# Retention: a chunk's output transposes in the bank of that output

### What is the reference?

```python
proj = h @ w_qkvg                      # q, k, v, g
o_f, s_f = retention_chunkwise(q, k, v, log_gamma[0], s0_fwd, False)
o_b, s_b = retention_chunkwise(flip(q), flip(k), flip(v), log_gamma[1], s0_bwd, True)
o = o_f + flip(o_b)
mu = mean(o, -1); var = mean(square(o - mu), -1)
o = (o - mu) * rsqrt(var + EPS) * gn_w
out = (silu(g) * o) @ w_o
```

### What does the change do?

`rc3` no longer takes the next bank of the `core` ring: it writes its transposes into the bank that `rc1` of the same chunk used (4 or 5). It doesn't call `take` there; it still waits for `RON`, which ScalarE signals when it has read that bank and written the normalised output. The bank's last reader is then VectorE's gate product (`RGV`), which the next `rc1` in that bank waits for. The `core` ring has one use less in every chunk, so the banks of the steps behind it change too.

```diff
@@ make_plan
         elif e[0] == "rc3":
-            add(*e, core.next(), now["o", e[1:]])
+            add(*e, now["b", e[1:]][0], now["o", e[1:]])
@@ pe_program
             elif kind == "rc3":
                 h, c, bk, o_ = a
                 pb = ps[:, bk, :].bitcast(BF16)
-                take(bk)
                 pe.wait_ge(RON, (h, c))
```

### What did one profiled run look like?

How to read it: one execution, slowest core, us unless ns; L and a number is a source line. 1 busy time by engine, 2 the same in 40 slices (tenths; PEclk the granted TensorE clock), 3 DMA queues, 4 the chain that set the end, 5 groups by cost and what they waited for, 6 DMA issues and landing times.

```text
span 1302.7 us, 22041 instructions; the slowest of 8 cores (1299.6 to 1302.7 us)
## 1 busy us (share of the span) xinstructions
PE 1209.4 (93%) x7510; PEld 634.2 (49%) x7510; DVE 739.2 (57%) x1257; ACT 545.0 (42%) x829; POOL 228.8 (18%) x308
## 2 busy tenths in 40 slices
PE   1678899999999999999999999999999999999996
PEld 0234466654444444444456666665444444444444
DVE  3266333347566557655675546374675566655657
ACT  1467888847411221122564645454662211122133
POOL 3145100014000000000324232323420000000022
PEclk9989999999999999999999999999999999999998
DMA  9951744410774446566221423324237233231104
GB/s 177 226 102 33 116 80 67 74 26 12 153 117 78 66 66 102 94 98 98 33 33 19 97 41 74 68 47 78 53 66 120 47 61 49 49 65 33 33 16 179
DMA packets 20700, 99.19 MB, mean 76 GB/s; under 512 B 3184, under 2 KB 6256, under 8 KB 10992
## 3 DMA queue, kind: packets, MB, share of 16 engines
q0 software_dynamic: 11696, 75.01, 35.7%
q1 hardware_dynamic: 8896, 22.77, 5.3%
HBM read 161.24 MB, written 11.53 MB: 133 GB/s over the span
## 4 chain that ended last, share of the span: by engine, by line
PE 82%; DVE 5%; DMA 4%; ACT 4%; issue 3%; POOL 0%; DVEq 0%; ACTq 0%; SPq 0%; POOLq 0%
PE ps L970 26%; PE ps L982 20%; PE ps L943 11%; PE ps L996 6%; PE ps L906 4%; PE ps L883 3%; DMA xT<-xin 2%; PE ps L1010 2%; PE ps L1022 2%; DMA wsl<-wqkv 2%; PE ps L834 2%; DVE xT L1362 2%; ACT arena L1115 1%; DVE arena L1354 1%; ACT hT L1115 1%
## 5 line engine op out<-in xcount | busy, mean ns | idle before, releaser
L1115 ACT ACTIVATE arena<-ps 128x512 f32<-128x512 f32 (+1 forms) x328 | 248.9, 772 | 475.0 <-PE ps L970 431.1
L970 PE MATMUL ps<-hT,wsl 128*128 128x512 bf16 x1536 | 337.7, 379 | 0.0
L1362 DVE SCALAR_TENSOR_TENSOR xT<-ps,modT,xT 128x512 f32<-128x512 f32 (+1 forms) x392 | 284.1, 737 | 83.1 <-PE ps L943 53.0
L982 PE MATMUL ps<-arena,wsl 128*128 128x512 bf16 x1152 | 256.7, 378 | 0.0
L1354 DVE TENSOR_TENSOR arena<-arena 128x512 bf16<-128x512 f32 x192 | 131.8, 692 | 194.1 <-ACT arena L1115 194.1
L970 PEld LDWEIGHTS ps<-hT,wsl 128*128 128x128 bf16 x1536 | 148.2, 98 | 178.5
L982 PEld LDWEIGHTS ps<-arena,wsl 128*128 128x128 bf16 x1152 | 106.7, 97 | 126.9
L943 PE MATMUL ps<-arena,wsl 128*128 128x512 bf16 (+1 forms) x640 | 129.3, 361 | 0.0
L789 PE MATMUL ps<-scT,wsl 128*128 128x2 bf16 x640 | 104.3, 165 | 0.0
L1679 POOL DMA_DIRECT2D wsl<-w x32 | 17.1, 533 | 437.3 <-PE ps L970 173.9
L943 PEld LDWEIGHTS ps<-arena,wsl 128*128 128x128 bf16 x640 | 63.1, 99 | 61.5 <-issue 1.2
(11 more groups left out here) (132 smaller groups left out, 1194.4 us busy)
## 6 DMA issues: line engine op xcount, KB each, us to landing
wsl<-w POOLq DMA_DIRECT2D x32, 1024.0 KB, 10.4
wsl<-w_mod POOLq DMA_DIRECT2D x24, 1024.0 KB, 12.0
wsl<-wr POOLq DMA_DIRECT2D x8, 1024.0 KB, 11.2
xT<-xin SPq DMA_DIRECT2D x3, 2048.0 KB, 18.4
yT<-xT SPq DMA_DIRECT2D x8, 512.0 KB, 2.9
wsl<-wqkv POOLq DMA_DIRECT2D x3, 1024.0 KB, 24.9
ns<-rsr SPq DMA_DIRECT2D x11, 256.0 KB, 4.1
wsl<-wo POOLq DMA_DIRECT2D x2, 1024.0 KB, 10.5
```

Source lines behind the costliest of these rows:

```text
L970: ins = mm(ps[:, bk, :], w8(("w1", l, g))[:, kc, oc * 128:(oc + 1) * 128], hT[:, kc, tsl(t)], start=kc == 0, stop=kc == 7)
L982: ins = mm(ps[:, bk, :], w4(("w2", l, g))[:, kc, oc * 128:(oc + 1) * 128], h1[:, G["units", l, g, t], kc, :], start=kc == 0, stop=kc == 3)
L1115: return nc.scalar.activation(out=out, in_=in_, func=func, **kw)
L1362: return nc.vector.scalar_tensor_tensor(out=out, in0=in0, scalar=scalar, in1=in1, op0=op0, op1=op1)
```

### What were the times without the change?

| what | value |
|---|---|
| time, median of 3 runs | 1303.32 us (1302.8 to 1303.5) |
| the profiled execution's own time | 1303.79 us |
| its span on the slowest core | 1302.7 us |
| TensorE matmul busy | 1209.4 us (93%) |
| VectorE busy | 739.2 us (57%) |
| ScalarE busy | 545.0 us (42%) |
| GpSimd busy | 228.8 us (18%) |
| chain of work that ended last | PE 82%, DVE 5%, DMA 4%, ACT 4%, issue 3% |

### Faster or slower?

The edit saved 0.61% of the run time.

The change makes the kernel faster: 1294.46 us median of 7 runs against 1303.44 us of the kernel before in the same comparison. The ratio is 0.9939, with a 95% interval from 0.9929 to 0.9948. The medians stand 9.0 us apart, and by the ratio it is 7.9 us (6.8 to 9.3).

The account below looks back on a forecast made before the run. TensorE, busy 93% of the retention stage, was taken to bound it; removed waits of 2.6 + 2.4 + 2.5 = 7.5 us, less 1 us given back, led to 1296.8 us, between 1294.0 and 1301.5.

Parts of the forecast that it names:

- What bounds it, and what goes: Retention stage: TensorE bounds it, and its waits for a shared bank before a chunk's transposes go, 7.5 us.
- What stays: Before the transposes: the rest of the 4.4 us idle, the last head's normalisation, stays after 2.6 us of it goes.
- The 1 us given back: Of the 7.5 us, 1 us returns because an earlier TensorE meets VectorE's state updates and the scores sooner.
- The size of one wait: Before the transposes: each wait priced at its noted idle, such as 0.65 us per head, 2.6 us for four.
- The shorter ring: Banks 6 and 7: one user less per chunk takes the other steps off each other's heels; no size given.
- The way to slower: VectorE reaches the gate late behind rope work; eight places cost 1.5 us each, about 1308 us; slower 0.06.

### Why was the prediction right, and where it was small?

The forecast was 1296.8 us, between 1294.0 and 1301.5; measured was 1294.46, in the range and the way forecast.

**What bounds it, and what goes: right.** The forecast said that TensorE's waits before a chunk's transposes were for a bank of the shared pair (6 and 7) still being read, by ScalarE's eviction of the k transposes, VectorE's state updates and ScalarE's copies of states, that these go with the change, and that they are 2.6 + 2.4 + 2.5 = 7.5 us. The idle before the transposes fell from 10.3 to 2.9 us, 7.4 us in 11 waits. That is the main cause. With the transposes in their own bank and every other step kept on its old bank the kernel took 1295.06 us, nearly all of the gain; with only chunk 0's transposes moved, the stage lost 3.3 us for the four waits that this removes. With the old banks, and the transposes merely put later in the order, the stage lost 8.5 us. So it was the standing still at that place that cost the time, by whatever means it is avoided.

**What stays: right.** The last head's wait for its normalised output was to stay; it is 1.9 + 1.0 us before and after.

**The 1 us given back: wrong in its place, and near in size by luck.** The forecast took 1 us off, because an earlier TensorE would meet VectorE's state updates and the scores sooner. The scores waited 1.8 us for the state updates before and 1.8 to 1.9 us after: nothing was given back in the stage. In the program VectorE's state update starts on TensorE's result, so the two move together. Something was given back behind the stage: the earlier TensorE meets VectorE while it scales the output projection's weights. Four matmuls then go at VectorE's pace, 0.8 us on six of eight cores, and on two the weights' transfer is late besides; on the slowest the price there is 1.7 us, 1.2 more than before.

**The size of one wait: too small.** The term took the idle time of the rows as the whole price. A wait costs more. The matmul records last 379 ns and follow each other at 216 ns (eight of them from 835.12 to 836.85 us), so that a group which doesn't wait begins 0.16 us before the record of the one ahead of it ends. A wait loses that overlap besides. Seen in the starts, in one head before (core 0) and after (core 1), the unit of projection matmuls ahead of the transposes, and the transposes:

```profile
828.86 1.91 PE L1010 MATMUL ps<-wsl,hT 128*128 128x256 bf16 x16
831.41 0.38 PE L1106 MATMUL ps<-identb,sqr 128*128 128x128 bf16 x4 [0.65 <-ACT arena L1115]
...
823.38 1.91 PE L1010 MATMUL ps<-wsl,hT 128*128 128x256 bf16 x16
825.13 0.39 PE L1105 MATMUL ps<-identb,sqr 128*128 128x128 bf16 x4
```

From the one start to the other it was 2.55 us and is 1.75: a wait noted as 0.65 us cost 0.8. In the same way the 0.51 us wait cost 0.68, and the 0.81 us wait 0.98. Ten of the eleven waits lie in the stretch from the first k projection to the last g projection, which is 8.9 us shorter: row by row they are 6.8 us of idle, and 10 x 0.16 = 1.6 us more, 8.4 in all. The Trainium skill ("TensorE: Matmul & The Clock Gate", Part 2, step "NX overlap — why back-to-back is faster than the latency suggests") says that the drain of one matmul overlaps the filling of the next, which a lone matmul can't hide. The trace agrees: the starts show 0.16 us lost by each wait besides its idle, the same as 379 less 216 ns. (The ends of the records are modelled, the starts are not.)

**The shorter ring: right, and small.** The forecast had it as a help without a price. With the ring stepping as before, the stage is 1.0 us longer than with the change, some 0.25 us per head, since a stored-state update gets the bank in which VectorE still multiplies the scores. In the kernel before that gap was there in part (0.06, 0.13, 0.22 and 0.13 us in the four heads), and these 0.5 us are the rest of the 8.9. In the times it is not to be told apart (0.9936 and 0.9939).

**The way to slower: a real wait, but hidden.** The next output matmuls in the same bank were to wait for VectorE's gate product. It ends 0.99 us ahead of them. With the transposes put right ahead of those matmuls the wait showed, four times 0.85 us, and the stage grew by 3.3 us (4.1 for the four waits, less 0.7 that the move saved elsewhere). VectorE did come 3.7 us late to one of the gate products, but not to one whose bank was wanted soon.

The sum then: in the retention stage 8.9 us. After it, on the slowest core, it is about even (402.6 and 402.8 us): the eleventh wait gone (0.9 us), 1.2 us more for the output projection's weights, and a wait for ScalarE near the end 0.3 us shorter. At the front 0.3 us, where the first k projection starts a little earlier (660.6 and 660.3 us). That is the 9.0 us between the spans, 1302.7 and 1293.7. So the forecast gain of 6.5 us was low by the unpriced overlap and the shorter ring; the 1 us that it took off nearly matches the 1.2 us lost at the output projection, where it expected nothing.

### What carries over to other kernels?

When an instruction waits both for its data and for a buffer, look which of the two ends last. If it is the buffer, a buffer that the data itself has just set free costs nothing more, as long as the next user of it comes late enough; here one unit of matmuls (1.75 us) covered the 1 us between the transposes' start and the end of the gate product, and without it the wait came back at 0.85 us each. Moving the waiting group one unit later in the order did as much here with no new buffer (1292.67 us). The Trainium skill ("Perfetto Trace Analysis", Optimizing Tensor Performance, Matmuls) advises that independent matmul groups rotate through different PSUM banks, so that the eviction of one overlaps the next group's matmuls; the shared pair of banks was such a rotation, and yet 7.4 us of idle stood before the transposes, because the group that took the bank next came with at most one unit of projection matmuls between.

### What did the runs show of the hardware that was not expected?

- A TensorE wait costs its idle time and about 0.16 us more. The other way round, a wait of little more than that shows no idle at all: stored-state updates that started 0.47 us after the transposes instead of 0.22 have no idle noted, and can be found only by comparing starts.
- A stage that is 9 us shorter can run into work that had room before: VectorE's scaling of the output projection's weights holds four matmuls to 0.40 us each on every core, and on two of eight, where their transfer was late too, TensorE stood up to 1.0 us.
- After the change the spans of the cores lie 6.3 us apart (1287.4 to 1293.7 us), 3.1 us before (1299.6 to 1302.7). The stage is nearly the same on all but one, so the rest is at the front (the first k projection starts between 656.1 and 660.8 us) and in the last stretch (400.7 to 402.8 us). There TensorE's granted clock parts the cores. On three of eight it was 0.5 (the level of 1.2 GHz) for 3.4 us shortly before the end, on core 1 from 1278.9 to 1282.3 us, after TensorE had stood still for 2.3 us and worked again for some 2 us. 15 or 16 matmuls of the last projection then started 213 ns apart instead of 109, 1.6 us in all, of which a shorter wait for ScalarE at the end gave 0.6 back. The other five cores kept the full clock there, after the same 2.3 us of standing still; what decided it is not shown. Before the change all eight cores had those 3.4 us, the slowest among them, so they are no part of the 9.0 us.
